# Summing the memory rows' squares on VectorE in a tree instead of on GpSimd one by one

## The diff under test

The squares of all eight memory tiles are written by ScalarE into a buffer of their own, `m_squares`. A new job `sum_m` has VectorE add them in three steps (four tiles onto four, two onto two, one onto one). GpSimd's seven additions for these rows are dropped, and with them ScalarE's waits for a free slot. The job `stat m` moves from the list of chunk 16 to the head of that of chunk 17, ahead of `m_lo` of tile 7. The counts that other statistics wait for are adjusted.

```diff
-    put(16, ("split",), ("stat", "m"), ("exp", 4))
-    put(17, ("m_lo", 7), ("split",))
+    put(16, ("split",), ("sum_m",), ("exp", 4))
+    put(17, ("stat", "m"), ("m_lo", 7), ("split",))
...
+        m_squares = sb("m_squares", [P, KT, MEM], F32, early)
...
                     if i[0] == "x":
                         pe.wait_ge(x_summed, 1)
+                    elif i[0] == "m":
+                        pe.wait_ge(m_summed, 1)
                     else:
-                        pe.wait_ge(sq_added, (KT - 1) * m)
+                        pe.wait_ge(sq_added, (KT - 1) * (m - 1))
...
                     src = memory(k)
-                    square("m", k, src, MEM)
+                    nc.scalar.activation(m_squares[:, k, :], src, ACT.Square).then_inc(m_squared, 1)
                     copy(mix_hi[:, k, 0:MEM], src, gains[:, GAIN["m"], k:k + 1]).then_inc(stream_hi, 1)
...
+                if what == "sum_m":
+                    dve.wait_ge(m_squared, KT)
+                    then(V.tensor_tensor(m_squares[:, 0:4, :], m_squares[:, 0:4, :], m_squares[:, 4:8, :], ALU.add))
+                    then(V.tensor_tensor(m_squares[:, 0:2, :], m_squares[:, 0:2, :], m_squares[:, 2:4, :], ALU.add))
+                    V.tensor_tensor(ssq[:, 1, 0:MEM], m_squares[:, 0, :], m_squares[:, 1, :], ALU.add).then_inc(m_summed, 1)
+                    return
...
-            add_squares("m")
-
             gp.wait_ge(pad_ready, 2)
```

More of the change, by code:

```diff
@@ L217 @@
 SCALED_BY_ACT = ()
-NO_PRODUCTS = ("m_tile", "m_lo", "differences", "square_x", "sum_x", "tables", "turn", "qblock", "k_out", "exp", "norm", "split")
+NO_PRODUCTS = ("m_tile", "m_lo", "differences", "square_x", "sum_x", "sum_m", "tables", "turn", "qblock", "k_out", "exp", "norm", "split")
 def plan_banks():
@@ L534, in build @@
         x_squared, x_summed = sem("x_squared"), sem("x_summed")
+        m_squared, m_summed = sem("m_squared"), sem("m_summed")
         rstd_ready, cols_ready = sem("rstd_ready"), sem("cols_ready")
@@ L1061, in sum_result @@
                 S, B = (psum[:, banks_of(len(GROUPS) - 1)[x], :] for x in (1, 2))
-                pe.wait_ge(sq_added, (KT - 1) * (m - 1) + KT - 2)
+                pe.wait_ge(sq_added, (KT - 1) * (m - 2) + KT - 2)
                 for t in range(2):
@@ L1066, in sum_result @@
                 turn_result(*Y_PARTS[0])
-                pe.wait_ge(sq_ready, KT * m)
+                pe.wait_ge(sq_ready, KT * (m - 1))
                 for t in range(2):
@@ L1138, in square @@
                 m = NORM[norm]
-                added = (KT - 1) * (m - 1) + max(k - SQ_SLOTS, 0)
+                added = (KT - 1) * (m - 2) + max(k - SQ_SLOTS, 0)
                 if added > 0:
                     act.wait_ge(sq_added, added)
-                if k == 0 and m >= 2:
+                if k == 0:
                     wait_full(act, ("stat", {2: "x", 3: "m", 4: "c"}[m]))
@@ L1681, in add_squares @@
                 m = NORM[norm]
-                n = MEM if norm == "m" else T
                 for k in range(1, KT - 1 if norm == "y" else KT):
-                    gp.wait_ge(sq_ready, KT * (m - 1) + k + 1)
+                    gp.wait_ge(sq_ready, KT * (m - 2) + k + 1)
                     if k > 1:
-                        gp.wait_ge(sq_added, (KT - 1) * (m - 1) + k - 1)
-                    nc.gpsimd.tensor_tensor(ssq[:, m % 2, 0:n], ssq[:, m % 2, 0:n], sq[:, k % SQ_SLOTS, 0:n], ALU.add).then_inc(sq_added, 1)
+                        gp.wait_ge(sq_added, (KT - 1) * (m - 2) + k - 1)
+                    nc.gpsimd.tensor_tensor(ssq[:, m % 2, :], ssq[:, m % 2, :], sq[:, k % SQ_SLOTS, :], ALU.add).then_inc(sq_added, 1)
             nc.gpsimd.memset(std[:, 0:P], 0.0).then_inc(warm_ready, 1)
```

## The computation

```python
def rmsnorm(x, g):
    xf = x.astype(jnp.float32)
    y = xf * lax.rsqrt(jnp.mean(xf * xf, axis=-1, keepdims=True) + EPS)
    return (y * g.astype(jnp.float32)).astype(x.dtype)

def mem_kv(mem, g_mem, w_ck, w_cv):
    m = rmsnorm(mem, g_mem)
    mk = (m @ w_ck).reshape(B, MEM_LEN, MEM_HEADS, MEM_HEAD_DIM)
    mv = (m @ w_cv).reshape(B, MEM_LEN, MEM_HEADS, MEM_HEAD_DIM)
    return mk, mv
```

## Where the time went without the edit

| what | before |
|---|---|
| time, median of 3 runs (lowest to highest) | 419.39 us (417.31 to 420.57) |
| the profiled execution: its time, its span | 416.81 us, 414.8 us |
| TensorE (PE) busy | 408.8 us, 99% of the span |
| VectorE (DVE) busy | 253.3 us, 61% |
| ScalarE (ACT) busy | 226.7 us, 55% |
| GpSimd (POOL) busy | 30.4 us, 7% |
| the chain that ended last, share of PE | 91% |

### Its profile

How to read it: one execution, slowest core, us unless ns; L and a number is a source line. 1 busy time by engine, 2 the same in 40 slices (tenths; PEclk the granted TensorE clock), 3 DMA queues, 4 the chain that set the end, 5 groups by cost and what they waited for, 6 DMA issues and landing times.

```text
span 414.8 us, 8425 instructions
## 1 busy us (share of the span) xinstructions
PE 408.8 (99%) x3372; PEld 383.7 (93%) x3372; DVE 253.3 (61%) x400; ACT 226.7 (55%) x392; POOL 30.4 (7%) x41
## 2 busy tenths in 40 slices
PE   9999999999999999999999999999999999999995
PEld 9999989986879998958899999999999999999995
DVE  5899989666255795543259777766767534454302
ACT  5876958725464574424267666666565443453313
POOL 1003026000000120000022000000000000010010
PEclk9999999999999999999999999999999999999999
DMA  8999958974988966999527536555456555545002
GB/s 284 388 386 364 285 208 253 342 266 168 393 312 315 378 233 235 366 342 344 217 103 253 205 136 195 199 188 171 182 202 204 195 179 186 187 161 184 2 2 104
DMA packets 37257, 96.60 MB, mean 233 GB/s; under 512 B 4186, under 2 KB 13274, under 8 KB 37082
## 3 DMA queue, kind: packets, MB, share of 16 engines
q1 hardware_dynamic: 35106, 92.24, 63.5%
q10 hardware_dynamic: 2112, 3.82, 2.6%
HBM read 91.73 MB, written 4.54 MB: 232 GB/s over the span
## 4 chain that ended last, share of the span: by engine, by line
PE 91%; DMA 3%; DVE 2%; SPq 1%; issue 1%; ACT 0%; DVEq 0%
PE psum L1104 75%; PE psum L826 5%; PE psum L1046 2%; DMA raw<-in_w_in 2%; PE psum L954 2%; PE psum L941 2%; DMA pages<-in_page_table 1%; PE psum L838 1%; PE psum L878 1%; SPq L772 1%; PE psum L887 1%; PE psum L925 1%; PE psum L947 0%; DVE rstd L1586 0%; SPq L767 0%
## 5 line engine op out<-in xcount | busy, mean ns | idle before, releaser
L1392 DVE TENSOR_TENSOR w_lo<-raw,w_hi 128x1024 fp32r<-128x1024 f32 x67 | 82.4, 1239 | 60.6 <-ACT w_hi L1124 60.4
L1124 ACT ACTIVATE w_hi<-raw 128x1024 fp32r<-128x1024 f32 (+1 forms) x73 | 73.9, 1020 | 58.4 <-PE psum L1104 44.8
L1104 PE MATMUL psum<-mix_hi,w_hi 128*128 128x264 f32 (+1 forms) x288 | 82.4, 286 | 0.0
L1104 PE MATMUL psum<-mix_hi,w_lo 128*128 128x264 f32 (+1 forms) x288 | 81.1, 282 | 0.0
L1104 PE MATMUL psum<-mix_lo,w_hi 128*128 128x264 f32 (+1 forms) x288 | 81.1, 282 | 0.0
L1104 PE MATMUL psum<-act_hi,w_hi 128*128 128x264 f32 x232 | 66.4, 286 | 0.3 <-DVE w_lo L1392 0.3
L1104 PE MATMUL psum<-act_lo,w_hi 128*128 128x264 f32 x232 | 65.6, 283 | 0.0
L1104 PE MATMUL psum<-act_hi,w_lo 128*128 128x264 f32 x232 | 65.3, 281 | 0.0
L1104 PEld LDWEIGHTS psum<-mix_hi,w_hi 128*128 128x128 f32 x288 | 54.0, 188 | 0.9 <-issue 0.8
L1104 PEld LDWEIGHTS psum<-mix_lo,w_hi 128*128 128x128 f32 x288 | 54.1, 188 | 0.1
L1104 PEld LDWEIGHTS psum<-mix_hi,w_lo 128*128 128x128 f32 x288 | 54.0, 188 | 0.0
(11 more groups left out here) (208 smaller groups left out, 814.8 us busy)
## 6 DMA issues: line engine op xcount, KB each, us to landing
raw<-in_w_down SPq DMA_DIRECT2D x20, 512.0 KB, 3.4
raw<-in_w_up SPq DMA_DIRECT2D x18, 512.0 KB, 3.9
raw_more<-in_w_up SPq DMA_DIRECT2D x14, 512.0 KB, 3.8
stage<-in_mem_v SPq DMA_DIRECT2D x12, 512.0 KB, 6.3
raw_more<-in_w_down SPq DMA_DIRECT2D x12, 512.0 KB, 4.3
stage<-in_cache_v SPq DMA_DIRECT2D x16, 256.0 KB, 6.6
keysT<-in_cache_k SPq DMA_DIRECT2D x16, 256.0 KB, 4.9
keysT<-in_mem_k SPq DMA_DIRECT2D x8, 512.0 KB, 6.4
```

Of the source, the lines that this page charges most:

```text
L1104: mm = pe.matmul(out, a, b, start=first and m == 0, stop=end_ and m == 2)
L1124: return nc.scalar.activation(out, in_, ACT.Copy, scale=scale)
L1392: V.tensor_tensor(lo_of(c), raw_of(c), hi_of(c).bitcast(F32), ALU.subtract).then_inc(w_lo_ready, 1)
```

## Timing with the edit

Change in run time: +0.78%.

| what | before | after |
|---|---|---|
| time, median of 13 runs (lowest to highest) | 417.71 us (417.26 to 420.57) | 421.19 us (419.66 to 422.80) |
| ratio to before, 95% interval | | 1.0078 (1.0063 to 1.0093) |
| the profiled execution: its time, its span | 416.81 us, 414.8 us | 422.80 us, 420.8 us |
| TensorE busy | 408.8 us, 99% | 412.1 us, 98% |
| GpSimd busy | 30.4 us | 23.4 us |

The kernel is slower by 0.78%, 3.3 us of 417.71; the two medians are 3.5 us apart. The profiled execution after the change happens to be the longest of its thirteen, so its span shows more than the median does.

A forecast was written before the change was run, and what follows sets the result against it. The prediction took TensorE, busy for 99% of the span, to bound the kernel. It added 2.4 us for the tree and 0.4 us for a second wait to 419.4 us, giving 422.2 us, between 419.4 and 425.0.

The forecast's parts named there:

- GpSimd's additions were off the path: At the memory statistic, starting at 64.41 us right behind the chunk before: dropping GpSimd's additions saves nothing there.
- VectorE comes to the tree only between 67.0 and 67.9 us: Behind the weights' low half: tree takes 2.4 us, ends between 69.4 and 70.3; TensorE waits 2.0 to 2.9 us.
- the longer time that the prediction named: On VectorE: a longer queue under GpSimd's earlier pooling sums would give 424.5 us.
- a second wait: At the chunk 3.3 us after the statistic: last memory tile's low half comes late, 0 to 0.9 us more lost.
- nothing else is in the sum: The whole sum: 419.4 + 2.4 + 0.4 = 422.2 us, from the starting time and the two waits.
- TensorE is full afterwards: Behind the two waits: TensorE is full, so little of the lost time comes back.
- the way to not slower that the prediction named: After the idle stretch: a later TensorE wait, for weights now landing in time, absorbs it; kernel ends at 419.5 us.

## Review

### Why the prediction was right in its sum, and where its steps missed

The statistic is TensorE's sum of the memory rows' added squares over the partitions; the tree is the three additions that VectorE now makes for it. The main cause of the slowdown is that TensorE, which had waited 0 us at the statistic, waits 2.25 us there for VectorE's tree. The trace shows the wait with the tree's last step as its releaser. Putting the tree ahead of the low half of a later chunk's weights on VectorE, with all else as changed, brought the loss from 0.78% down to 0.24% and the wait to 0.72 us; putting the statistic back into its old slot, where TensorE comes earlier, made the wait 5.07 us and the loss 1.75%.

- That GpSimd's additions were off the path, so that dropping them saves nothing: right. TensorE met their sum without a wait in the old slot at 64.41 us, and in the slot after it as well (with the statistic moved alone and GpSimd still adding: ratio 1.0007, interval 0.9993 to 1.0022).
- That VectorE comes to the tree only between 67.0 and 67.9 us, and TensorE waits 2.0 to 2.9 us, 2.4 in the sum: right. The tree ran from 67.07 to 69.47 us, TensorE came at 67.2, and the wait was 2.25 us. The low half of the weights ahead of it took 1.43 us in place of 2.19, since GpSimd's pooling sums, the last three from 62.38 us on for 3.69 us, now ended at 66.07 us and no longer ran beside all of it. So the longer time that the prediction named, 424.5 us for a VectorE slowed by these sums, didn't come: they had ended a microsecond ahead of the tree.
- That a second wait follows, 0 to 0.9 us and 0.4 in the sum, for the last memory tile's low half behind root and reciprocal: this step failed, for that wait was 0. The table load was hidden (it ran from 66.58 us, while ScalarE waited for TensorE), and the low half was ready at 72.89 us, ahead of the chunk at 74.85 us. TensorE's slower clock didn't hide the wait: in the run that kept the clock at full with products of no use, it was 72.67 us against 73.10. What came in its place is a wait of about 0.3 us at another place: the column form's root, pushed back on ScalarE with its table load, frees the bank in which the next group's second product tile is built. The size of the term, 0.4 us, was near by luck. Moving the statistic one more slot later showed that it is a real chain: no wait for the tree, but 1.46 us at that bank, and 0.56% slower.
- That nothing else is in the sum: this missed a term. Behind the 2.25 us of idle time TensorE's granted clock was at the lower level, 1.2 GHz, from 70.4 to 73.8 us in the profiled execution, which cost it 1.5 us. With products of no use in the idle time, the statistic still waited for the tree, the clock stayed at full, and the kernel was 0.50% slower in place of 0.78%, a difference of 1.2 us. The changed kernel's own executions give less: six of thirteen have a lower mean clock and are 1.3 us longer than the rest, 0.6 us on average. The Trainium skill, "TensorE: Matmul & The Clock Gate", section "What's actually happening", says that "the default state is throttled, and activity releases the throttle"; this case's trace agrees, with 0.53 of full from 71 to 74 us behind the idle stretch, and full again from 73.8 us, with TensorE at work.
- That TensorE is full afterwards, so little comes back: borne out. At 104 us the trace is still 4.3 us behind that of before, about what the stretch from 67 to 80 us lost. So the way to not slower that the prediction named, that a later wait takes in the idle time, didn't come.

The sum forecast 2.8 us more; measured were 3.3 us (0.0078 times 417.71). The tree's wait of 2.25 us, the gap of 0.3 us and 0.6 to 1.2 us for the clock make 3.2 to 3.8 us. The absolute time came out lower than the 422.2 us forecast, at 421.19, because the kernel before, at 419.39 us in three runs, stood at 417.71 in thirteen.

What stays open: the profiled execution is 6.0 us longer than that of before, and 1.7 us of that arise after 120 us, 0.5 us of it at a wait for a later sum of GpSimd and 0.8 us at a transfer of memory values. No run settles whether these come from the change or differ from execution to execution: the first shows in no other profiled execution, the second also with the statistic moved alone (0.7 us), without the tree. The medians, 3.5 us apart, leave little room for them. What the lower clock costs on average stays between 0.6 and 1.2 us. With the statistic moved one slot more, the trace explains 1.6 of the 2.3 us; the rest goes with three executions at a lower mean clock, of which there is no trace.

### What to carry to other kernels

An engine that is busy for 61% on average is no free place for work whose result the bottleneck engine meets in order: look at what stands ahead of that work in the same queue and when the bottleneck arrives, here 67.2 us against 69.5. Moving a producer to another engine also moves it behind that engine's own queue; swapping two jobs of the queue was worth 2.3 of the 3.3 us here. And when a statistic is moved later to hide its producer, follow the whole chain behind it, down to the banks that it frees.

### What the runs showed of the hardware

A single idle stretch of 2.25 us was enough for TensorE's clock to fall to the lower level behind it, but not each time: the mean clock points to it in six of thirteen executions (0.993 to 0.996, against 0.997 or more in all thirty-three of the kernel before whose clock was listed). After 5.07 us, with the statistic back in its old slot behind the tree, it showed in four of four (0.990 to 0.995), and in the profiled one it lasted from 67.9 us, still inside the idle time, to 74.7 us.

VectorE's additions took longer while GpSimd was adding: 1.75 and 1.11 us in place of 1.21 and 0.69 when the tree stood first and GpSimd's sums ran until 66.58 us. The Trainium skill, "SBUF — State Buffer", section "Terms", says that the two arbitrate for a shared pair of ports, held for a full instruction, so that "the loser **fully blocks**". The trace of before agrees: the low half of a memory tile that began with GpSimd's 2.00 us addition at 63.20 us took 2.29 us. After the change it began at 63.85 us, ahead of GpSimd's next addition at 63.99 us, and took 0.47 us.
